# Blocks of four time steps in the S5 recurrence of a hybrid decoder step, with the order of the front rewritten

## The chip, the cores and the metric

One Trainium2 chip, one core. The metric is the device time of one execution in microseconds (us); lower is better. A run is compared by the median of its executions.

## The reference, cut to what matters

One layer for 256 prompt tokens and 8 sample tokens (264 columns in all), width 1024, float32:

- RMSNorm, then one projection `xn @ w_in` whose columns are split into q (8 heads of 64), k and v (2 heads of 64 each) and u (512 columns, 32 groups of 16).
- Sliding-window attention (window 128, ALiBi, sinks) on q, k, v; the samples attend to a cache of 128 positions.
- The S5 part on u, 32 groups with 64 complex states each:

```
lam_bar = exp(lam * step)
b_bar   = ((lam_bar - 1) / lam) * b          # 64 x 16 per group
x[t]    = lam_bar * x[t-1] + b_bar @ u[t]    # 256 steps, complex, diagonal
y[t]    = Re(c @ x[t]) + d * u[t]            # 16 per group
y       = gelu(y);  y = y * sigmoid(y @ w_glu + b_glu)
```

  The last state of the prompt and the next state of each sample are outputs too.
- Both halves are normed, concatenated and go through `w_out`; then a router, the top 4 of 32 experts (12 MB of weights each), a gated embedding and a final norm.

## The kernel before, in words

Everything is transposed: features on the partitions, tokens along the free axis. Each engine has its own program, and they meet by counting semaphores (`Z["name"]`). There is no scheduler: the order of the work is the order of the calls in each engine's program.

- SP (`sp`, L340 to L376) issues all large loads in one queue: w_in, w_glu, w_out and small things first, then the cache (behind `q_ps` 6, the six projections for q, k and v), the up-projection slabs of the first expert (eight of 1 MB each), and its down slabs behind `mix_ps` (the output projection).
- TensorE (PE) first turns and norms the tokens (L492 to L505). `project_u` (L511) makes the four 128-row tiles of u, 8 matmuls each. The 2048 complex states are 16 tiles of 128 (two groups each). For tile i, `drive(i)` (L556) multiplies b_bar by u for all 256 steps: one matmul for the real and one for the imaginary part, weights 32x128, 256 columns. `read_out(i)` (L591) multiplies c by the states of tile i: four matmuls, weights 128x32, 256 columns. A loop over i interleaves drive(i+1), read_out(i) and pieces of the rest, from the tables AT_ at the head of the file (drive(i) waits for DVE's read of tile i-2, read_out(i) for `rot_ready`, the end of scan(i)): `project_one` (L599, k, v, q), `kv_to_tokens` (L619), `scores` (L630), `p_transposes` (L664), `values` (L675), the samples' attention (L692 to L713). `drive_samples` (L565) and `read_out_samples` (L575) do the 8 samples' S5. Then the gated unit (L760), the norm's sums (L773) and the output projection (L797). Router and experts follow from L808; the experts' matmuls are L894, L908 and L925.
- VectorE (DVE) does the recurrence in `scan(i)` (L1373 to L1395): the drive is turned by a table of cosines and sines so that the decay becomes real, scanned over 256 steps twice (L1389, L1390, real and imaginary), and turned back. Before that it builds the block weights of b (L1356 to L1360). It also does the softmax pieces of the attention (`biases` L1406, `attended` L1423 to L1435).
- GpSimd (POOL) makes the two tables of tile i by one complex product (L278 to L283) and the last state (L461, L462).
- ScalarE (ACT) copies projections out of PSUM (L1098, L1117), the turned weights of b and c (L1102 to L1110), does exponentials (L1130), gelu (L1174, one instruction for all 1056 columns) and the gated unit's sigmoid (L1179).

```
for i in range(ST + 1):
    if i + 1 < ST:
        drive(i + 1)
    if i >= 1:
        read_out(i - 1)
...
    if i < 6:
        project_one(i)
```

Of the kernel before, what the change touches and what calls it, by code (L numbers as in the profile page):

```python
# [22 lines left out]
ALU = mybir.AluOpType  # L23
# [3 lines left out]
P = 128  # L27
# [11 lines left out]
ST = G // 2  # L39
NE, TOPK, FF = 32, 4, 1024  # L40
# [15 lines left out]
K_PAR = K_SBIAS + WIN + 1  # L56
K_HALF = K_PAR + 2
# [14 lines left out]
AT_KVTOK, AT_SCORES, AT_VALUES, AT_TURN = 6, (6, 9), (8, 12), (11, 15)  # L72
AT_S_SCORES, AT_S_TURN, AT_S_VALUES = 13, 15, 16
AT_SPREAD, AT_BIAS, AT_ATTENDED, AT_SCALE, AT_TURNED = 7, (7, 10), (9, 13), (10, 14), (11, 15)
AT_S_BIAS, AT_S_OWN = 14, 15

U_BANK = (0, 1, 2, 7)
# [6 lines left out]
def shape_constants():  # L84
# [11 lines left out]
    k[:, K_PAR] = (i // H) % 2 == 0  # L96
    k[:, K_PAR + 1] = (i // H) % 2 == 1
# [12 lines left out]
def hybrid_layer(nc, A, O):  # L110

    ctx = ExitStack()
    with ctx:
# [14 lines left out]
        s5_mem = up_flat[:, 6 * 2 * FF:8 * 2 * FF]  # L128
        cos_t = s5_mem[:, 0:512].rearrange("p (a t) -> p a t", a=2)
        sin_t = s5_mem[:, 512:1024].rearrange("p (a t) -> p a t", a=2)  # L130
        tmp_t = s5_mem[:, 1024:1280]
        prod_p = s5_mem[:, 1280:1792].rearrange("p (r t) -> p r t", r=2)
        z_in = s5_mem[:, 1792:2304].rearrange("p (r t) -> p r t", r=2)
        rot_c = s5_mem[:, 2304:3328].rearrange("p (a r t) -> p a r t", a=2, r=2)
# [39 lines left out]
        rot_s = part(1024).rearrange("p (a r t) -> p a r t", a=2, r=2)  # L174
        b_t = [part(512).rearrange("p (k n) -> p k n", k=4) for _ in range(2)]
        c_t = [part(512).rearrange("p (k n) -> p k n", k=4) for _ in range(3)]
        lo = [part(256).rearrange("p (a b) -> p a b", a=ST) for _ in range(2)]
        hi = [part(256).rearrange("p (a b) -> p a b", a=ST) for _ in range(2)]
        pt = part(16 * P).rearrange("p (k n) -> p k n", k=16)
        kc_t = part(NB * (WIN + 1)).rearrange("p (b n) -> p b n", b=NB)  # L180
        spread = part(NB * 72)
        pcols = part(7 * ST).rearrange("p (a b) -> p a b", a=7)
# [4 lines left out]

        u_spread = bu_s[:, 0].rearrange("p (c j) b -> p c j b", j=4)
        last = part(2 * ST).rearrange("p (r a) -> p r a", r=2)
        mini = part(2 * P)  # L190

        rows = fb[:].rearrange("p a b -> p (a b)")[:, 0:16 * P]
# [92 lines left out]
        def power_square(eng, chain, base, n_, scratch):  # L285
# [3 lines left out]
            return out  # L289

        def powers(eng, chain, tab, base, n_, scratch):

            eng.memset(tab[0][:, :, 0:1], 1.0)
            eng.memset(tab[1][:, :, 0:1], 0.0)
            for r in range(2):
# [1515 lines left out]
```

## Time and profile before

| what | value |
|---|---|
| median of 3 runs | 1346.15 us (1344.64 to 1350.28) |
| the profiled execution, its own time | 1345.19 us |
| its span | 1343.4 us |
| mean granted TensorE clock | 0.962 |
| TensorE busy | 1249.5 us, 93% of the span |
| VectorE, ScalarE, GpSimd busy | 371.6, 182.1, 98.8 us |
| first matmul of the u projections (L511) | 26.09 us |
| first matmul of the output projection (L797) | 175.93 us |
| first matmul L908 of the experts | 246.81 us |

The span is the time from the first to the last instruction of the profiled execution; its own time contains it and 1.8 us around it. The front is what lies before 175.93 us. The clock is given as a share of full speed: 1.00 is 2.4 GHz, 0.50 is 1.2 GHz. A float32 matmul is two records in the trace of TensorE, a transpose is one.

### The profile page before, as it was taken

How to read it: one execution, taken by the hardware profiler on the slowest of the kernel's cores; microseconds unless marked ns; L12 is line 12 of the kernel's file. 1: busy time of each engine (PE TensorE's matmuls, PEld its weight loads, DVE VectorE, ACT ScalarE, POOL GpSimd, SP SyncE). 2: the span in 40 equal slices, each digit the busy share in tenths (PEclk: the TensorE clock that was granted, in tenths of full speed). 3: DMA queues.
4: the chain of work that ended last, by engine and by line, in shares of the span. 5: the costliest groups of instructions: out<-in, count | busy, mean ns of one | idle time of the engine just before them, and what ended most of it. 6: DMA issues, size and time to landing. Idle time of an engine off the chain costs nothing.

```text
span 1343.4 us, 15541 instructions
## 1 busy us (share of the span) xinstructions
PE 1249.5 (93%) x5839; PEld 595.0 (44%) x5839; DVE 371.6 (28%) x700; ACT 182.1 (14%) x338; POOL 98.8 (7%) x214
## 2 busy tenths in 40 slices
PE   3997888899999999999999999999999999999875
PEld 3754665443434343434344343434344343434354
DVE  6899724112121111111221111111211211121233
ACT  2113322101010110101110101101110101100022
POOL 4665300000000000000000000000000000000000
PEclk8996998999999999999999999999999999998888
DMA  9322123597999999999999999999999999998400
GB/s 312 124 93 100 41 99 126 213 395 319 422 382 412 418 405 423 384 423 407 422 406 423 403 411 420 404 423 405 422 402 422 396 415 411 405 382 366 184 1 33
DMA packets 72238, 438.45 MB, mean 326 GB/s; under 512 B 13616, under 2 KB 16816, under 8 KB 21472
## 3 DMA queue, kind: packets, MB, share of 16 engines
q1 hardware_dynamic: 71632, 437.60, 80.2%
q10 hardware_dynamic: 576, 0.45, 0.1%
q8 instruction: 19, 0.31, 0.1%
q14 instruction: 11, 0.09, 0.0%
HBM read 436.65 MB, written 2.41 MB: 327 GB/s over the span
## 4 chain that ended last, share of the span: by engine, by line
PE 88%; DVE 6%; issue 2%; ACT 2%; DMA 0%; ACTq 0%; DVEq 0%; SPq 0%
PE ps L908 38%; PE ps L925 18%; PE ps L894 10%; PE ps L864 5%; PE ps L797 2%; PE ps L1037 2%; PE ps L511 2%; PE ps L916 2%; PE ps L591 1%; PE ps L867 1%; PE ps L556 1%; PE ps L980 1%; PE ps L934 1%; PE ps L599 1%; PE ps L760 1%
## 5 line engine op out<-in xcount | busy, mean ns | idle before, releaser
L908 PE MATMUL ps<-ring_up,region 128*64 128x512 f32 x2112 | 463.5, 597 | 2.6 <-issue 1.4
L908 PEld LDWEIGHTS ps<-ring_up,region 128*64 128x64 f32 x2112 | 163.8, 138 | 284.3 <-issue 282.4
L925 PE MATMUL ps<-ring_dn,region 128*64 128x512 f32 x1056 | 246.9, 622 | 12.4 <-issue 11.0
L1684 DVE TENSOR_SCALAR region<-ps 128x512 f32<-128x512 f32 x33 | 22.8, 692 | 716.4 <-PE ps L908 716.4
L925 PEld LDWEIGHTS ps<-ring_dn,region 128*64 128x64 f32 x1056 | 82.6, 142 | 163.6 <-issue 161.5
L894 PE MATMUL ps<-region,n_tok 128*128 128x128 f32 (+1 forms) x768 | 136.1, 307 | 0.0
L894 PEld LDWEIGHTS ps<-region,n_tok 128*128 128x128 f32 (+1 forms) x768 | 104.2, 187 | 41.2 <-issue 12.2
L1226 ACT ACTIVATE region<-region 128x512 f32<-128x512 f32 x33 | 20.8, 630 | 501.3 <-DVE region L1684 501.3
L478 POOL COPY region<-kst 128x64 f32 (+1 forms) x33 | 7.8, 238 | 990.8 <-PE ps L908 990.8
L1238 ACT ACTIVATE region<-ps 64x512 f32<-64x512 f32 x66 | 39.1, 592 | 269.9 <-PE ps L925 269.5
L864 PE MATMUL ps<-region 128*128 128x512 f32 (+1 forms) x136 | 65.9, 606 | 2.6 <-issue 1.3
L908 PE MATMUL ps<-region 128*64 128x512 f32 x264 | 62.7, 592 | 0.0
L1676 DVE TENSOR_TENSOR x_tok<-x_tok,ps 128x1024 f32<-128x1024 f32 x36 | 43.9, 1218 | 34.8 <-PE ps L864 32.6
L1662 DVE TENSOR_TENSOR region<-ps,vecs 128x512 f32<-128x512 f32 x32 | 22.1, 692 | 83.6 <-PE ps L894 83.6
L1228 ACT ACTIVATE region<-ps 128x512 f32<-128x512 f32 x33 | 19.7, 597 | 163.5 <-PE ps L916 163.5
L864 PEld LDWEIGHTS ps<-region 128*128 128x128 f32 (+1 forms) x136 | 23.2, 191 | 33.6 <-issue 32.2
L908 PEld LDWEIGHTS ps<-region 128*64 128x64 f32 x264 | 20.6, 137 | 36.0 <-issue 36.0
L797 PE MATMUL ps<-fb,ring_dn 128*128 128x264 f32 x128 | 30.3, 399 | 2.0 <-DVE fb L1493 2.0
L511 PE MATMUL ps<-fa,ring_up 128*128 128x264 f32 x96 | 25.5, 426 | 5.9 <-issue 5.9
L916 PE MATMUL ps<-kst,region 128*128 128x128 f32 x132 | 25.4, 317 | 5.7 <-DVE region L1691 5.7
L1037 PE MATMUL ps<-fb,ring_up 128*128 128x264 f32 x128 | 28.9, 387 | 0.4 <-DVE fb L1760 0.4
L916 PEld LDWEIGHTS ps<-kst,region 128*128 128x128 f32 x132 | 18.6, 208 | 21.5 <-DVE region L1691 19.6
(354 smaller groups left out, 886.7 us busy)
## 6 DMA issues: line engine op xcount, KB each, us to landing
ring_up<-in_w_up_dram SPq DMA_DIRECT2D x264, 1024.0 KB, 12.0
ring_dn<-in_w_down_dram SPq DMA_DIRECT2D x132, 1024.0 KB, 7.9
ring_up<-in_w_in_dram SPq DMA_DIRECT2D x4, 1280.0 KB, 10.0
ring_dn<-in_w_out_dram SPq DMA_DIRECT2D x1, 4096.0 KB, 25.0
ring_up<-in_w_ple_gate_dram SPq DMA_DIRECT2D x4, 1024.0 KB, 7.1
x_tok<-in_x_prompt_dram SPq DMA_DIRECT2D x2, 512.0 KB
ring_up<-in_w_glu_dram SPq DMA_DIRECT2D x1, 1024.0 KB, 15.0
region<-in_w_ple_proj_dram SPq DMA_DIRECT2D x1, 1024.0 KB
```

Of the source, the lines that this page charges most:

```text
L511: m = mm(bank(b, T), lhs(k), fa[:, k, :], start=(k == 0), stop=(k == KD - 1))
L797: m = mm(bank(o % 4, T), w_out[:, k, o * P:(o + 1) * P], fb[:, k, :], start=(k == 0), stop=(k == KD - 1))
L864: m = mm(ps[:, SHARE_B[c][half], :], weights[rows_, t0:t0 + P], outputs(half), start=True, stop=True)
L894: m = mm(ps[:, X_B[k // 4], (k % 4) * P:(k % 4 + 1) * P], n_tok[0:nt, c, k * P:(k + 1) * P], sel[0:nt, c].rearrange("p a s -> p (a s)"), s ...
L908: m = mm(ps[64 * (q % 2):64 * (q % 2) + 64, q // 2, :], xe[:, k, slots] if k < UP else one_hot, w, start=(k == 0), stop=(k == UP))
L916: m = tr(ps[:, T_B, j * P:(j + 1) * P], by_row[:, j // 2, j % 2], ident)
L925: m = mm(ps[64 * half:64 * half + 64, O_B, :], act_t[:, f % 4, 64 * (f // 4):64 * (f // 4) + 64], ring_dn[:, f, 512 * half:512 * half + 51 ...
L1037: m = mm(bank(b_, T), w_gate[:, k, o * P:(o + 1) * P], fb[:, k, :], start=(k == 0), stop=(k == KD - 1))
L1238: m = f(out_e[C * a:C * a + C, half], ps[64 * half:64 * half + 64, 4], ACT.Copy)
L1662: V.tensor_tensor(xe[:, 4 * h:4 * h + 4], ps[:, (2, 5)[h]].rearrange("p (k s) -> p k s", k=4), col(vecs[:, V_FFN + 4 * h:V_FFN + 4 * h + 4 ...
L1676: V.tensor_tensor(xh, xh, ps[0:nt, b_:b_ + 2, :], ALU.add).then_inc(Z["cmb_read"], 1)
L1684: V.tensor_scalar(g_lim, bank(0), LIMIT, None, ALU.min).then_inc(Z["g_rdy"], 1)
```

## The change

The recurrence is written for blocks of four steps, 64 blocks. With e[k] = lam_bar^k b_bar and f[j] = c lam_bar^j:

- **drive**: v[n] = sum over the four steps of e[3-s] u[4n+s]. u is laid out so that the four steps of a block are stacked on the partitions (`u_blk`, 4 x 32 rows), and the weights are 128x128 (`e_t`): one matmul for each tile and part, 64 columns.
- **carry**: states x[4n+3] = lam_bar^4 x[4n-1] + v[n], by turned scans over 64 blocks. All 8 tiles of a half lie in one scan of 512 columns, with a decay of 0 at each tile's first block (`through_blocks`, two halves).
- **readout**: y of a block's four steps = f[1..4] times the state carried in (two matmuls) plus a Toeplitz matrix of the block's own u (`intra`, one matmul), all 128x128 weights and 64 columns. The term d u sits on the diagonal of `intra` (`within_direct`).
- The matrices e and f are built on chip from powers of lam_bar: e by DVE (L1463 to L1478), turned by PE (`turn_drive`, 32 transposes, L553) and copied by ACT (L1164); f by POOL and DVE. `within_blocks` (L587) multiplies e and f into the 32x128 pieces of `intra`, which ACT and POOL lay out.
- ACT makes `u_blk` straight from PSUM with 16 copies of 32x128 for each half (L1150), and five for the samples' columns (L1155, L1156). The gelu reads PSUM in 32 pieces of 32x128 (L1246).
- `drive_samples` (L577) now has 32 matmuls, weights 32x128, 8 columns (8 matmuls, 128x128 weights, 32 columns before).
- The tables of POOL become one table for all tiles, by ACT's Sin (L1168, L1169).
- The interleaving loop is gone. Scores, values, samples and gated unit follow in a new order, and the state outputs are copied and stored earlier. SP issues w_glu after `v_ps` 3, w_out and final_g after the readout, and the first expert's slabs 0 to 4 and 6 earlier.

The core of the diff (line numbers in the text are those of the changed file for new functions):

```diff
@@ TensorE @@
-            for i in range(ST + 1):
-                if i + 1 < ST:
-                    drive(i + 1)
-                if i >= 1:
-                    read_out(i - 1)
...
+            def turn_drive(half):
+                pe.wait_ge(Z["e_bd_sb"], 2)
+                for f in range(4):
+                    r, quad = f // 2, 2 * half + f % 2
+                    n_ = 4 * half + f
+                    if n_ >= 2:
+                        pe.wait_ge(Z["e_sb"], n_ - 1)
+                    for j in range(4):
+                        m = tr(ps[:, 4 + n_ % 2, j * P:(j + 1) * P],
+                               e_bd[r][:, 4 * quad + j].rearrange("p k g h -> p (k g h)"), ident)
+                    m.then_inc(Z["e_ps"], 1)
+            def drive(half):
+                pe.wait_ge(Z["e_sb"], 4 * half + 4)
+                pe.wait_ge(Z["u_blk_sb"], half + 1)
...
+                for r in range(2):
+                    for i in range(8):
+                        m = mm(ps[:, (6, 0)[half] + r, BLOCKS * i:BLOCKS * (i + 1)], e_t[:, r, 8 * half + i],
+                               u_blk[:, 8 * half + i], start=True, stop=True)
+                m.then_inc(Z["v_ps"], 1)
+            def drive_samples():
+                pe.wait_ge(Z["us_sb"], 2)
+                for r in range(2):
+                    for i in range(ST):
+                        m = mm(ps[:, 4, (ST * r + i) * NB:(ST * r + i + 1) * NB], e_t[0:32, r, i], u_s[0:32, i],
+                               start=True, stop=True)
+                m.then_inc(Z["v_ps"], 1)
+            def within_blocks():
+                pe.wait_ge(Z["f_sb"], 2)
+                for i in range(ST):
+                    c, q = divmod(i, 4)
+                    for r in range(2):
+                        m = mm(ps[32 * q:32 * q + 32, 5, P * c:P * c + P],
+                               e_bd[r][:, i, 0].rearrange("p g h -> p (g h)"),
+                               f_bd[r][:, i, 0:STEPS].rearrange("p j g h -> p (j g h)"), start=(r == 0), stop=(r == 1))
+                m.then_inc(Z["k_ps"], 1)
+            def read_out(half):
+                pe.wait_ge(Z["x_states"], half + 1)
+                pe.wait_ge(Z["m_sb"], 2)
+                for i in range(8 * half, 8 * half + 8):
+                    out = ps[:, 2 + half, BLOCKS * (i % 8):BLOCKS * (i % 8 + 1)]
+                    for r in range(2):
+                        mm(out, f_bd[r][:, i, 1:].rearrange("p j g h -> p (j g h)"), states[:, r, i, 0:BLOCKS],
+                           start=(r == 0), stop=False)
+                    m = mm(out, intra[:, i], u_blk[:, i], start=False, stop=True)
+                m.then_inc(Z["y_rot"], 1)
...
+            project_u(0)
+            project_u(1)
+            turn_drive(0)
+            drive(0)
+            project_u(2)
+            project_u(3)
+            turn_drive(1)
+            drive(1)
+            drive_samples()
+            project_one(0)
+            project_one(1)
+            within_blocks()
+            for n_ in range(2, 6):
+                project_one(n_)
+            kv_to_tokens()
+            read_out_samples()
+            scores(0)
+            read_out(0)
+            read_out(1)
+            turn_states()
+            p_transposes(0)
+            cache_transposes(0)
+            values(0)
+            cache_transposes(1)
+            scores(1)
+            sample_scores()
+            gated_unit()
+            att_transposes(0)
+            turn_sample_probs()
+            p_transposes(1)
+            sample_values()
+            values(1)
+            ssm_sums()
+            sample_norm()
+            att_transposes(1)
+            turn_sample_outputs()
@@ ScalarE @@
+            def block_copies(half):
+                act.wait_ge(Z["u_ps"], 2 * half + 2)
+                for k in range(STEPS):
+                    for q in range(4):
+                        i0 = 8 * half + q
+                        m = f(u_blk[32 * k:32 * k + 32, i0:i0 + 5:4],
+                              ps[32 * q:32 * q + 32, 2 * half:2 * half + 2, STEPS - 1 - k:SEQ:STEPS], ACT.Copy)
+                m.then_inc(Z["u_blk_sb"], 1)
...
+            block_copies(0)
+            drive_copies(0)
+            block_copies(1)
+            drive_copies(1)
+            def unit_input():
+                for half in range(2):
+                    act.wait_ge(Z["y_rot"], half + 1)
...
+                    for t in range(STEPS):
+                        for q in range(4):
+                            f(y_t[32 * q:32 * q + 32, 2 * half:2 * half + 2, t:SEQ:STEPS],
+                              by_tile[32 * t:32 * t + 32, :, q], ACT.Gelu_apprx_tanh)
@@ VectorE @@
+            def through_blocks(half):
+                dve.wait_ge(Z["v_ps"], half + 1)
+                V.tensor_tensor(p1, v, cs, ALU.mult)
...
+                V.tensor_tensor(w[:, 0], p1[:, 0], p2[:, 1], ALU.add)
...
+                V.tensor_tensor_scan(v[:, 0], decay[:, at], w[:, 0], 0.0, ALU.mult, ALU.add)
+                chain(V.tensor_tensor_scan(v[:, 1], decay[:, at], w[:, 1], 0.0, ALU.mult, ALU.add))
```

`p1` and `p2` are 128x1024, `w[:, 0]` and each scan 128x512.

How the order moves, at three places.

TensorE before, from the first u projection: rows L511 are `project_u`, L529 and L541 the transposes of c and b, L556 `drive`, L591 `read_out`, L565 `drive_samples`, L599 `project_one`.

```order
L511 MATMUL ps<-fa,ring_up 128x264 x16
L529 MATMUL ps<-kst,region 128x128 x8
L534 MATMUL ps<-kst,fb 128x128 x2
L511 MATMUL ps<-fa,ring_up 128x264 x8
L541 MATMUL ps<-kst,region 128x128 x8
L556 MATMUL ps<-region 128x256 x2
L511 MATMUL ps<-fa,ring_up 128x264 x8
L556 MATMUL ps<-region 128x256 x2
L511 MATMUL ps<-fa,ring_up 128x264 x8
```

TensorE after, from the same place: L533 `project_u` (at the end `project_one`), L553 `turn_drive`, L568 `drive`, L577 `drive_samples`.

```order
L533 MATMUL ps<-fa,ring_up 128x264 x16
L553 MATMUL ps<-kst,ring_dn 128x128 x8
L553 MATMUL ps<-kst,ring_up 128x128 x8
L568 MATMUL ps<-final_g,ring_up 128x64 x16
L533 MATMUL ps<-fa,ring_up 128x264 x16
L553 MATMUL ps<-kst,ring_dn 128x128 x8
L553 MATMUL ps<-kst,ring_up 128x128 x8
L568 MATMUL ps<-final_g,ring_up 128x64 x16
L577 MATMUL ps<-region,ring_up 128x8 x32
L533 MATMUL ps<-fa,ring_up 128x264 x16
```

All u and v work comes before the projections for k, v and q; each half's drive stands directly behind the transposes that make its weights, and all 32 sample matmuls stand in one piece.

ScalarE after, from the first Sin to the first copy of k: L1150 and L1155 are the small copies of u, L1164 the copies of the turned e that TensorE waits for.

```order
L1168 ACTIVATE region<-region 128x1024
L1169 ACTIVATE region<-region 128x1024
L1150 ACTIVATE final_g<-ps 32x2x64 x16
L1155 ACTIVATE region<-ps 32x2x8 x4
L1156 ACTIVATE region<-ps 128x2x8
L1164 ACTIVATE ring_up<-ps 128x512 x4
L1150 ACTIVATE final_g<-ps 32x2x64 x16
L1155 ACTIVATE region<-ps 32x2x8 x4
L1156 ACTIVATE region<-ps 128x2x8
L1164 ACTIVATE ring_up<-ps 128x512 x4
```

In each half the 21 small copies stand ahead of the four large ones on ScalarE; before, four copies of 128x264 (L1098) did the same for all of u.

VectorE after, the first half of `through_blocks`, whole, which takes the place of eight runs of `scan`:

```order
L1508 TENSOR_TENSOR n_tok<-ps,region 128x1024
L1509 TENSOR_TENSOR n_tok<-ps,region 128x1024
L1510 TENSOR_TENSOR region<-n_tok 128x512
L1511 TENSOR_TENSOR region<-n_tok 128x512
L1514 SCALAR_TENSOR_TENSOR ps<-ring_dn,region 128x512
L1515 SCALAR_TENSOR_TENSOR ps<-ring_dn,region 128x512
L1516 TENSOR_TENSOR n_tok<-ps,region 128x1024
L1517 TENSOR_TENSOR n_tok<-ps,region 128x1024
```

Eight tiles now pass in ten instructions of this kind; before, each tile took eight (L1382 to L1395).

## Rows read from the trace of the kernel before

**Rows 1.** The page: busy time of the engines, and the chain that ended last, by engine.
```profile
PE 1249.5 (93%) x5839; PEld 595.0 (44%) x5839; DVE 371.6 (28%) x700; ACT 182.1 (14%) x338; POOL 98.8 (7%) x214
...
PE 88%; DVE 6%; issue 2%; ACT 2%; DMA 0%; ACTq 0%; DVEq 0%; SPq 0%
```

**Rows 2.** Windows: stretch, length, busy PE PEld DVE ACT POOL, clock, DMA share, GB/s.
```profile
26.10:175.90 149.80, 129.36 (x722) 85.94 (x723) 124.99 (x264) 38.27 (x91) 78.91 (x144) 0.91 0.31 117
36.40:103.70 67.30, 61.21 (x415) 39.47 (x413) 59.73 (x111) 9.78 (x25) 41.88 (x72) 1.00 0.31 110
103.70:117.30 13.60, 10.76 (x36) 7.46 (x36) 12.62 (x24) 6.86 (x19) 9.19 (x16) 0.50 0.37 157
124.10:131.00 6.90, 6.90 (x18) 2.93 (x16) 6.55 (x12) 4.14 (x17) 0.07 (x1) 0.51 0.00 0
264.00:267.50 3.50, 0.66 (x6) 0.48 (x4) 2.67 (x4) 0.63 (x1) 0.24 (x1) 1.00 1.01 426
267.50:274.30 6.80, 6.11 (x17) 1.79 (x17) 0.00 (x0) 0.60 (x1) 0.00 (x0) 0.50 0.80 317
```

**Rows 3.** Timeline of PE, 26 to 60 us: start, length, line, shapes, count, idle before.
```profile
26.09 10.26 PE L511 MATMUL ps<-fa,ring_up 128*128 128x264 f32 x32 [5.89 <-issue]
36.19 1.04 PE L529 MATMUL ps<-kst,region 128*128 128x128 f32 x8
37.07 0.38 PE L534 MATMUL ps<-kst,fb 128*128 128x128 f32 x2
...
43.06 1.13 PE L556 MATMUL ps<-region 32*128 32x256 f32 x4 [1.17 <-ACT region L1110]
44.12 3.83 PE L511 MATMUL ps<-fa,ring_up 128*128 128x264 f32 x16
...
53.74 1.05 PE L591 MATMUL ps<-ring_up,region 128*32 128x256 f32 x4
...
55.59 1.97 PE L565 MATMUL ps<-region 128*128 128x32 f32 x16
57.39 2.92 PE L511 MATMUL ps<-fa,ring_up 128*128 128x264 f32 x12
```

**Rows 4.** Groups of PE, 20 to 176 us: shapes, count, busy us, mean ns.
```profile
L599 PE MATMUL ps<-fa,ring_up 128*64 128x264 f32 x128 | 15.1, 389 | 0.0
...
L575 PE MATMUL ps<-region 128*32 128x8 f32 x64 | 1.1, 179 | 0.0
```

**Rows 5.** Timeline of PE, 105 to 142 us.
```profile
105.86 1.97 PE L664 MATMUL ps<-kst,n_tok 128*128 128x128 f32 x8 [6.04 <-ACT small L1132]
108.51 3.67 PE L675 MATMUL ps<-kv_tok,region 128*128 128x64 f32 x16 [0.69 <-ACT region L1140]
112.12 2.07 PE L556 MATMUL ps<-region 32*128 32x256 f32 x4
...
138.18 2.00 PE L675 MATMUL ps<-kv_tok,region 128*128 128x64 f32 x16 [0.69 <-ACT region L1140]
...
141.89 1.13 PE L556 MATMUL ps<-region 32*128 32x256 f32 x4
```

**Rows 6.** DVE's line L1390 alone: ns of the shortest, median and longest.
```profile
L1390 DVE TENSOR_TENSOR_SCAN ps<-region,ring_up x16: 672/912/1161, 47.0 to 153.5; 128x256 f32<-128x256 f32 x16
```

**Rows 7.** Groups of DVE, 0 to 176 us: count, busy us, mean ns.
```profile
L1360 DVE TENSOR_TENSOR region<-ring_up 64x256 f32<-64x256 f32 x4 | 2.7, 680 | 0.1
...
L1357 DVE TENSOR_TENSOR ring_up<-region 128x256 f32<-128x256 f32 x2 | 1.8, 895 | 0.0
```

**Rows 8.** Groups of ACT, 0 to 176 us: shapes, count, busy us, mean ns, idle.
```profile
L1174 ACT ACTIVATE region<-region 128x1056 f32<-128x1056 f32 x1 | 1.1, 1083 | 6.3 <-DVEq L1555 6.3
...
L1106 ACT ACTIVATE region<-ps 128x256 f32<-128x256 f32 x1 | 0.4, 403 | 0.0
L1094 ACT ACTIVATE region<-ps 128x112 f32<-128x112 f32 x1 | 0.3, 264 | 5.0 <-PE ps L505 5.0
```

**Rows 9.** Timeline of PE, 140 to 182 us: the first matmuls of the output projection.
```profile
175.93 6.30 PE L797 MATMUL ps<-fb,ring_dn 128*128 128x264 f32 x21 [1.95 <-DVE fb L1493]
```

More of the change, by code:

```diff
@@ L39 @@
 ST = G // 2
+STEPS = 4
+BLOCKS = SEQ // STEPS
 NE, TOPK, FF = 32, 4, 1024
@@ L457, in last_state @@
[L457 to L469 removed]
+            for r in range(2):
+                nc.gpsimd.memset(e_bd[r], 0.0).then_inc(Z["zeroed"], 1)
@@ L472, in _ @@
+            pool.wait_ge(Z["k_rdy"], 2)
+            pool.wait_ge(Z["zeroed"], 5)
+            for k in range(STEPS):
+                for q in range(2):
+                    chain(nc.gpsimd.tensor_copy(*lay(k, q)))
+            nc.gpsimd.nop().then_inc(Z["m_sb"], 1)
             pool.wait_ge(Z["region_free"], 1)
@@ L723, in turn_sample_outputs, with gated_unit @@
                 tr(ps[:, 4, 0:64], s_o[:].rearrange("p a d -> p (a d)"), ident[0:64, 0:64]).then_inc(Z["s_otps"], 1)
+            def gated_unit():
+                pe.wait_ge(ld_wglu, 16)
+                pe.wait_ge(Z["gelu"], 1)
+                pe.wait_ge(Z["state_sb"], 1)
+                for c in range(KM):
+                    for k in range(KM):
+                        m = mm(bank(c, T), w_glu[:, k, c * P:(c + 1) * P], y_t[:, k, :], start=(k == 0), stop=(k == KM - 1))
+                    m.then_inc(Z["glu_ps"], 1)
@@ L1353, in _, with wide @@
-            t1, t2 = (prod_p[:, r].rearrange("p (a h) -> p a h", h=H) for r in range(2))
-            for r, (f0, f1, op) in enumerate(((fr, fi, ALU.subtract), (fi, fr, ALU.add))):
-                V.tensor_tensor(t1, b_raw[:, 0], f0, ALU.mult)
-                chain(V.tensor_tensor(t2, b_raw[:, 1], f1, ALU.mult))
+            ramp = n_flat[:, 0:2048]
+            def wide(a, n_, **dims):
+                return ramp[:, 1024 * a:1024 * a + n_]
+            one = [lam[:, r, 0] for r in range(2)]
@@ new lines, in _ @@
+            two = [lam[:, r, 1] for r in range(2)]
+            chain(V.tensor_copy(lam[:, :, 0], pcols[:, 1:3]))
+            complex_product(V.tensor_tensor, chain, two, one, one, [wide(a, ST) for a in range(2)])
+            complex_product(V.tensor_tensor, chain, [lam[:, r, 2:4] for r in range(2)],
+                            [x.unsqueeze(1).to_broadcast([P, 2, ST]) for x in two], [lam[:, r, 0:2] for r in range(2)],
+                            [wide(a, 2 * ST).rearrange("p (j i) -> p j i", j=2) for a in range(2)])
@@ new lines, in _ @@
+            V.engine_nop().then_inc(Z["s5_sb"], 1)
+            dve.wait_ge(ld_b, 32)
+            dve.wait_ge(Z["norm_ps"], 6)
+            fr, fi = col(pcols[:, 3], H), col(pcols[:, 4], H)
+            bq = [wide(0, 1024)[:, 256 * a:256 * a + 256].rearrange("p (i h) -> p i h", i=ST) for a in range(4)]
+            V.tensor_tensor(bq[0], b_raw[:, 0], fr, ALU.mult)
+            V.tensor_tensor(bq[1], b_raw[:, 1], fi, ALU.mult)
+            V.tensor_tensor(bq[2], b_raw[:, 1], fr, ALU.mult)
+            chain(V.tensor_tensor(bq[3], b_raw[:, 0], fi, ALU.mult))
```

668 lines of the change are left out of this document (323 added, 345 removed).

## The prediction

> **What bounds the kernel now.** I read the page first. TensorE is busy for 93% of the span and makes 88% of the chain that ended last; VectorE makes 6% [rows 1]. The change touches only what lies before the output projection, which starts at 175.93 us [rows 9]. So the question is when that start comes; behind it nothing changes but the clock level at which the output projection is met. Then I read windows: from 26.1 to 175.9 us TensorE is busy for 129.4 us of 149.8, 86%, and VectorE for 125.0 [rows 2]. VectorE is full too, but from 36.4 to 103.7 us TensorE is busy for 61.2 us of 67.3: it hardly waits for the scans. A front with light VectorE gives back at most the 20.4 us in which TensorE idles. What counts is TensorE's own work, its new waits and its clock.
>
> The same windows show the clock. It was 1.00 from 36.4 to 103.7 us; from 103.7 to 117.3 it was 0.50, after a stretch that ends in an idle of 6.04 us [rows 2, 5]. It fell again before 124.1. Later, a stretch from 264.0 to 267.5 with only 0.66 us of matmuls was followed by 0.50 to 274.3, though TensorE was busy for 6.11 of those 6.80 us [rows 2]. [...]
>
> **What TensorE sheds (at full clock).** The transposes of c and b, 8 at L529 and 8 at L541: 8 take 36.19 to 37.07, 0.88 us, so 1.8 us. Sixteen drives, each 43.06 to 44.12: 1.06 x 16 = 17.0. Sixteen readouts, each 53.74 to 55.59: 1.85 x 16 = 29.6. The sample drive, 55.59 to 57.39: 1.8 [rows 3]. Together 50.2 us.
>
> **What it takes on.** 32 transposes of e at 0.88 for 8: 3.5. Drives: 32 matmuls with 128x128 weights and 64 columns; the 16 of L675 (32 records and two more) take 138.18 to 141.89, 0.232 each [rows 5], so 7.4. Readouts: 48 of the same, 11.1. The 32 sample matmuls (32x128 weights, 8 columns) have no row of their own. The 8 of L565, 128x128 weights and 32 columns, take 0.225 each [rows 3]; the floor is the 1.1 us that the 32 narrow ones of L575 take in all [rows 4], the ceiling the 0.53 of a drive matmul, 17 us. I take 0.225, since the weights have the same 128 columns: 7.2. `within_blocks`, 32 matmuls in four column groups: between 1.1 (all side by side) and 7.4 (none); as L599's pairs go, 0.236 each (15.1 us for 64) [rows 4], halved for 128 columns instead of 264, I take 3.7 as a cautious middle. c's new small matmuls fall into the 5.89 us in which TensorE waits for w_in [rows 3] and cost nothing. Sum 32.9: **TensorE sheds 17.3 us.**
>
> **The waits.** Now TensorE idles for 20.4 us of the stretch. New ones:
>
> - After the first two u projections (end about 36.3 us) TensorE wants e. VectorE, free of the powers, starts on it at about 27 us: 6 products of 256 columns, then 4 of 768 and 4 half-height strided ones of 768, beside GpSimd's 1024-wide ones. By L1357 (0.895 for 256, beside GpSimd) and L1360 (0.680 for 64x256 strided) [rows 7] the wide ones would be 2.7 and 2.0; a wide one alone should be nearer to 0.9. Together 9 to 22 us, I take 15: ready at 42, a wait of 6 us (0 to 12).
> - In each half the 21 small copies stand ahead of the copies of e on ScalarE. A copy of 128x112 takes 0.264 and one of 128x256 0.403 [rows 8], so one of 128 columns 0.2 to 0.27, in all 4 to 5.5 us. In the first half the wait for e hides them; in the second TensorE can do 8 transposes (0.9 us) and waits about 4 (2 to 6).
> - The gelu: one instruction of 1.08 us becomes 32 at 0.2 to 0.27, 6.4 to 8.6 us. Scores, values and sample scores cover some 5; wait 3 (0 to 6).
> - The norm's sums wait for values(1), VectorE's `attended`, the sigmoids' products and ScalarE's table loads and queued state stores: 6 us (3 to 8).
> - Turns of PSUM banks and the last pieces before the output projection: 8, where such waits now make 10 of the 20.4.
>
> That makes 27 us against 20.4: **+6.6**. w_glu, w_out and the cache come late but have over 20 us of cover each, and their queue is otherwise idle; I cost them at nothing.
>
> **The clock.** Before, the two slow stretches and the one up to 32 us hold 10.8 + 6.9 us of busy time [rows 2] and 6 of the 10.3 us of L511 [rows 3]: 23.7, half of it lost, 11.8. After, the first stays (3). The wait for e lets the clock fall; transposes, drive(0) and part of the next projections, some 16 us at half clock, lose 8. The wait in turn_drive(1) lets it fall again. Behind it stand drive(1) and 32 sample matmuls of 8 columns each, the emptiest stretch of all; at half clock 8 matmuls of L675 took 108.51 to 112.12, 0.45 each instead of 0.232 [rows 5], so these two lose 7.4 + 7.2, and the projection after them 1.7 until the clock is back: 16.3. The last waits lose 1.7. Sum 29.0: **+17.2**.
>
> The Trainium skill, TensorE: Matmul & The Clock Gate, section LDWEIGHTS, says that a load costs its columns divided by 1.2 in ns, whatever the rows and without a term for the granted clock. By that the sample matmuls, two loads each, would take 6.8 us at either level and the sum would be lower by about 7 us. The rows of L675 doubled at half clock, with weights of the same 128 columns, so I go by the rows.
>
> **Sum.** -17.3 + 6.6 + 17.2 = +6.5, to 182.4 us for the start of the output projection. Its first matmuls meet half clock as before (the clock fell there too), so this carries through: 1345.19 + 6.5 = 1351.7 by the profiled execution. The median of the runs is 0.96 above it: **1353 us**. About 0.5% (6.7 us) is what a measurement of this kernel can tell from no change.
>
> **The rivals.**
>
> *The clock holds (faster).* The deciding point is the wait in turn_drive(1), with the samples behind it. If ScalarE is through with its small copies early enough (0.17 us each), TensorE meets the samples at full clock; with 128-column loads back to back the array may count as active. Then only the falls at 26, 36 and before the gated unit stay: 3 + 8 + 1.7 against 11.8, and waits shorter by 2. -17.3 + 4.6 + 0.9 = -11.8, 1334 us; if the wait for e is short too, 8 less, 1326. For it: from 36.4 to 103.7 us the clock held for 67 us through many small waits [rows 2]. Against it: 0.66 us of work in 3.5 let it fall, and eight columns for each load of weights is as thin a stream as there is. Chance 0.32.
>
> *The build is the bound (much slower).* VectorE's work on e and f meets GpSimd's wide products. L1390 takes 0.672 alone and up to 1.161 us beside GpSimd [rows 6]. If every instruction of e is stretched so, e comes at 49 us, the wait is 12, and f and the Toeplitz pieces are late for the readout as well (3 more): +9 on the sum, 1362. The Trainium skill, SBUF — State Buffer, section Terms, says that the pair of ports shared by the two engines is locked for a whole instruction and that the loser fully blocks. By that each of VectorE's two-input instructions could wait out a whole GpSimd product of 1024 columns; the trace shows an addition of 0.49 us at most, with GpSimd's products 256 columns wide; what one of 1024 columns adds, no row shows. Chance 0.18.
>
> *The samples keep their price (no change).* If the 64 loads of weights, not the matmuls, set the pace of the sample drive, and if a load does not slow with the granted clock, the 7.2 us lost there at half clock are not lost: -0.7, 1345. Against it, the pairs of L675 are loads with few columns too, and they doubled. This is what the page's formula above would make of the whole. Chance 0.15.
>
> *The forecast* has 0.35.
>
> **Range and chances.** The bounds of the waits (about 6 either way) and the rival that is faster reach from 1326 to 1364; leaving out the ends, 1332 to 1364. The forecast's own range is 1347 to 1359. Faster by over 0.5% (below 1339.4): most of the first rival, 0.31. Slower by over 0.5% (above 1352.9): half of the forecast (0.18), the whole of the build rival (0.18), and 0.06 for stalls that no row before shows, 0.42. Within: the rest of the forecast and most of the third rival, 0.27.
>
> **What would show it.** In the profile after: TensorE's groups for the drives (32 matmuls, 7.4 us if at full clock, 14.8 at half), the readouts (11.1) and the samples (7.2 or 14.4); an idle of about 6 us before the first transposes of e, released by VectorE's build, of about 4 in the second set, released by ScalarE, of 3 before the gated unit and 6 before the norm's sums. VectorE's busy time should fall by about 50 us. The granted clock between 57 and 90 us decides between forecast and first rival: 0.5 there is the forecast, 1.0 the rival. I am wrong altogether if the output projection starts before 165 us with the clock low, for then the matmuls were mis-sized, or if anything behind 176 us changes by more than 2 us against its own start.

## The result and the profile after

The changed kernel takes 1354.78 us (median of 20 runs), the kernel before 1345.51 in runs beside it: ratio 1.0068, 95% interval 1.0057 to 1.0079. It is slower by 0.7%. Forecast was 1353 us, slower. Only one execution of each kernel has a trace, so how much of the 9.3 us between the medians arises where is read from one pair.

The profiled execution has a span of 1351.8 us against 1343.4, 8.4 more. Windows of it over the front, with columns as in [rows 2]:

```profile
26.60:181.50 154.90, 119.26 (x817) 100.23 (x817) 77.01 (x141) 65.43 (x178) 31.63 (x23) 0.83 0.31 118
...
40.00:46.00 6.00, 3.00 (x14) 2.63 (x15) 5.84 (x5) 3.69 (x14) 5.79 (x4) 0.52 0.00 0
46.00:60.00 14.00, 12.61 (x76) 10.88 (x74) 13.76 (x8) 2.64 (x8) 9.52 (x4) 0.96 0.00 0
66.00:74.00 8.00, 7.31 (x34) 6.90 (x32) 1.25 (x3) 0.78 (x2) 0.00 (x0) 0.50 0.01 2
74.10:87.90 13.80, 13.80 (x66) 13.78 (x65) 9.64 (x10) 0.00 (x0) 0.00 (x0) 0.50 0.00 0
87.90:97.00 9.10, 9.10 (x37) 7.27 (x40) 3.47 (x10) 0.39 (x1) 0.00 (x0) 0.81 0.34 115
```

From the first u projection to the output projection it is 154.9 us now, 149.8 before [rows 2]. TensorE is busy for 119.3 us of them, 10.1 less than before; it idles for 35.6, 15.2 more. VectorE fell from 125.0 to 77.0 us of busy time: the scans are gone as a load, but TensorE had hardly waited for them. The timeline of TensorE shows where the idle is (start, length, line, idle before):

```profile
26.57 9.04 PE L533 MATMUL ps<-fa,ring_up 128*128 128x264 f32 x32
43.00 1.97 PE L553 MATMUL ps<-kst,ring_dn 128*128 128x128 f32 x8 [7.39 <-DVEq L1480]
44.80 1.97 PE L553 MATMUL ps<-kst,ring_up 128*128 128x128 f32 x8
47.46 3.79 PE L568 MATMUL ps<-final_g,ring_up 128*128 128x64 f32 x32 [0.69 <-ACT ring_up L1164]
51.08 7.34 PE L533 MATMUL ps<-fa,ring_up 128*128 128x264 f32 x32
58.26 1.04 PE L553 MATMUL ps<-kst,ring_dn 128*128 128x128 f32 x8
64.43 1.97 PE L553 MATMUL ps<-kst,ring_up 128*128 128x128 f32 x8 [5.13 <-ACT ring_up L1164]
67.08 7.09 PE L568 MATMUL ps<-final_g,ring_up 128*128 128x64 f32 x32 [0.69 <-ACT ring_up L1164]
74.10 13.82 PE L577 MATMUL ps<-region,ring_up 32*128 32x8 f32 x64
87.85 9.13 PE L533 MATMUL ps<-fa,ring_up 128*128 128x264 f32 x32
```

and later, another answer of the same view:

```profile
147.29 10.11 PE L764 MATMUL ps<-region,ring_up 128*128 128x264 f32 x32 [9.53 <-issue]
...
162.69 3.79 PE L705 MATMUL ps<-kv_tok,region 128*128 128x64 f32 x32
173.40 3.72 PE L771 MATMUL ps<-region,kst 128*128 128x264 f32 x8 [6.93 <-ACT region L1290]
...
181.48 24.32 PE L832 MATMUL ps<-fb,ring_dn 128*128 128x264 f32 x96 [1.96 <-DVE fb L1631]
...
242.22 8.41 PE L929 MATMUL ps<-region,n_tok 128*128 128x128 f32 x48
251.41 8.78 PE L943 MATMUL ps<-ring_up,region 128*64 128x512 f32 x32 [0.78 <-DVE region L1781]
```

Four waits carry it: 7.4 us for e, 5.1 inside `turn_drive(1)`, 9.5 before the gated unit, 6.9 before the norm's sums. The output projection starts at 181.48, 5.55 us later than before [rows 9]; the experts' L943 starts 4.6 us later (251.41 against 246.81): the first 96 records of the output projection took 24.3 us instead of 23.0, but the router met the full clock and took 3.8 instead of 5.7. The rest of the 8.4 us arises at the end: from L943 to the last combine nothing differs, but in the last combine (L864 before, L899 after) the clock fell to half. Groups of TensorE in the last 25 us of the experts, before and after:

```profile
L864 PE MATMUL ps<-region 64*128 64x512 f32 x8 | 3.9, 611 | 1.3 <-ACT region L1232 1.3
...
L867 PE MATMUL ps<-region 64*64 64x512 f32 x4 | 1.1, 614 | 0.0
```
```profile
L899 PE MATMUL ps<-region 64*128 64x512 f32 x8 | 6.8, 998 | 1.3 <-ACT region L1329 1.3
L902 PE MATMUL ps<-region 64*64 64x512 f32 x4 | 2.0, 1084 | 0.0
```

That is 3.8 us. It belongs to single executions rather than to the change: nothing of that code was changed, and of the twelve traces of the changed kernel and its variants five met half clock there and seven did not. Single executions vary by more than that: 1348.6 to 1361.1 us after.

The rows of ScalarE, VectorE and GpSimd that bear on the waits, groups and lines of the changed kernel (L1246 is the gelu, L1150 the copies of u, L1475 a product of e on VectorE, L439 an instruction with two inputs on GpSimd):

```profile
L1246 ACT ACTIVATE region<-ps 32x128 f32<-32x128 f32 x32 | 12.4, 388 | 0.4
L1150 ACT ACTIVATE final_g<-ps 32x128 f32<-32x128 f32 x32 | 8.6, 268 | 11.4 <-PE ps L533 11.1
```
```profile
32.94 3.10 DVE L1475 TENSOR_TENSOR n_tok<-region 128x768 f32<-128x768 f32 x1
...
39.61 1.14 DVE L1475 TENSOR_TENSOR n_tok<-region 128x768 f32<-128x768 f32 x1
```
```profile
32.44 2.79 POOL L439 TENSOR_TENSOR region<-region 128x1024 f32<-128x1024 f32 x1
```

### The profile page after: what moved, and what is told of

Same layout as the page of the kernel before. It is cut to its first block, busy times and chain, and to the rows that moved or that the text cites. A ratio compares the mean times of both kernels' runs of the same rounds, so it can differ in the third digit from the quotient of the medians.

```text
span 1351.8 us, 15552 instructions
## 1 busy us (share of the span) xinstructions
PE 1245.0 (92%) x5966; PEld 612.6 (45%) x5966; DVE 327.2 (24%) x553; ACT 209.9 (16%) x426; POOL 55.1 (4%) x70
## 4 chain that ended last, share of the span: by engine, by line
PE 89%; DVE 5%; issue 2%; ACT 2%; DMA 0%; ACTq 0%; DVEq 0%
PE ps L943 38%; PE ps L960 18%; PE ps L929 10%; PE ps L899 5%; PE ps L832 2%; PE ps L1072 2%; PE ps L951 2%; PE ps L902 1%; PE ps L533 1%; PE ps L628 1%; PE ps L577 1%; PE ps L568 1%; PE ps L764 1%; PE ps L1015 1%; PE ps L969 1%
## 5 line engine op out<-in xcount | busy, mean ns | idle before, releaser
L943 PE MATMUL ps<-ring_up,region 128*64 128x512 f32 x2112 | 463.5, 597 | 2.6 <-issue 1.4
L943 PEld LDWEIGHTS ps<-ring_up,region 128*64 128x64 f32 x2112 | 164.1, 138 | 284.0 <-issue 282.1
L899 PE MATMUL ps<-region 128*128 128x512 f32 (+1 forms) x136 | 68.7, 629 | 2.6 <-issue 1.3
L943 PE MATMUL ps<-region 128*64 128x512 f32 x264 | 62.7, 592 | 0.0
L899 PEld LDWEIGHTS ps<-region 128*128 128x128 f32 (+1 forms) x136 | 23.9, 196 | 35.1 <-issue 33.8
L943 PEld LDWEIGHTS ps<-region 128*64 128x64 f32 x264 | 20.6, 137 | 36.0 <-issue 36.0
L832 PEld LDWEIGHTS ps<-fb,ring_dn 128*128 128x128 f32 x128 | 26.0, 205 | 7.0 <-issue 2.1
```

The source lines that it names most:

```text
L832: m = mm(bank(o % 4, T), w_out[:, k, o * P:(o + 1) * P], fb[:, k, :], start=(k == 0), stop=(k == KD - 1))
L899: m = mm(ps[:, SHARE_B[c][half], :], weights[rows_, t0:t0 + P], outputs(half), start=True, stop=True)
L943: m = mm(ps[64 * (q % 2):64 * (q % 2) + 64, q // 2, :], xe[:, k, slots] if k < UP else one_hot, w, start=(k == 0), stop=(k == UP))
```

## The experiments

The theory after the first reading (A): the waits make the clock fall, and what stands behind them pays. Its rival (B): the 32 sample matmuls, 8 columns for each load of 128, bring the clock down or keep it down by themselves, whatever is ahead of them. Beside these, the wait before the gated unit was three times as long as forecast, and its cause had to be found. All ratios are to the kernel before, of runs on the same chip; for the changed kernel it is 1.0068 (1.0057 to 1.0079). Starts and durations are those of the one profiled execution of each kernel.

### The samples' drive later

```diff
-            drive_samples()
             project_one(0)
             project_one(1)
+            drive_samples()
```

> The changed kernel with one move: drive_samples stands behind project_one(0) and project_one(1) instead of ahead of them. Theory A (the samples cost 13.8 us because they meet the half clock that the wait in turn_drive(1) left): the two projections take part of the half clock instead (about 11 us instead of 9.1), the 32 sample matmuls then take 7 us, the output projection starts 4 to 6 us earlier, near 176. Theory B (a stream of 8 columns for each load of 128 columns makes the clock fall or keeps it down by itself): the samples take 7 us or more but the clock falls within or behind them, within_blocks and the next projections are slower, and nothing or less than 3 us is gained.

Measured: 1353.77 us, ratio 1.0039 (1.0012 to 1.0065); output projection at 178.15, 3.3 us earlier. The samples took 9.3 us. Windows: the projections ahead of them, their first part, their end.

```profile
78.00:82.00 4.00, 4.00 (x19) 3.42 (x18) 3.96 (x4) 0.39 (x1) 0.00 (x0) 1.00 0.00 0
83.00:87.00 4.00, 4.00 (x36) 3.79 (x34) 0.99 (x2) 0.39 (x1) 0.00 (x0) 1.00 0.00 0
89.00:93.00 4.00, 4.00 (x29) 3.98 (x33) 0.37 (x2) 0.00 (x0) 0.00 (x0) 0.50 0.00 0
```

They met the full clock (from 78.0 us on), and it fell under them, at 88.2 us, 5 us after they began, with TensorE busy for all of the time and no wait near. That is B, in one execution. But they took 9.3 us instead of 13.8, so what was ahead of them counts too, as A says; the 3.3 us lie between the two expectations. By the ratios this kernel can't be told from the changed one.

### The wait ahead of them filled

```diff
                     n_ = 4 * half + f
+                    if n_ == 6:
+                        for _ in range(5):
+                            mm(ps[:, 0, 0:512], ident, w_in[:, 0, 0:512], start=True, stop=True)
                     if n_ >= 2:
```

> The changed kernel with five matmuls of 128x128 weights and 512 columns added in the 5.1 us wait inside turn_drive(1), into a PSUM bank that drive(1) overwrites; nothing else changes. Theory A (the idle there makes the clock fall, and the fall is what drive(1) and the samples pay): drive(1) takes 3.7 instead of 7.1 us, the samples 7 instead of 13.8, the output projection starts 8 to 12 us earlier. Theory B (the samples' stream itself is too thin): drive(1) is fast, the samples fall to half clock within a few us and what follows is slow, gain 3 to 6 us.

Measured: 1351.56 us, ratio 1.0044 (1.0016 to 1.0072), again not to be told from the changed kernel; output projection at 183.71, 2.2 us later than in the changed kernel (there was a second fall in this execution: its first drive took 4.9 us and the u projections behind it 9.6; from the start of the second set of transposes on, it is 1.0 us shorter than the changed kernel). Windows, the added matmuls first:

```profile
62.00:66.00 4.00, 4.00 (x14) 2.05 (x13) 3.96 (x4) 3.84 (x15) 0.00 (x0) 1.00 0.00 0
66.00:70.00 4.00, 2.46 (x15) 1.37 (x13) 1.26 (x3) 3.09 (x10) 0.00 (x0) 1.00 0.00 0
71.00:75.00 4.00, 4.00 (x20) 4.00 (x20) 0.00 (x0) 0.00 (x0) 0.00 (x0) 0.50 0.00 0
76.00:94.00 18.00, 18.00 (x74) 17.05 (x75) 13.02 (x20) 0.00 (x0) 0.00 (x0) 0.50 0.14 52
```

The clock outlasted the wait, as A says, but fell at about 70 us, 0.7 us into the drive, behind 4 us in which TensorE was busy for 2.5 us (the end of the added matmuls, 4 transposes, the start of the drive). It then stayed at half through the drive (6.4 us) and all samples. Filling the wait put the fall off and gained nothing clear. Since the clock had fallen before the samples began, this run does not decide between A and B; neither expectation came true.

### Nearly no samples

```diff
-                    for i in range(ST):
+                    for i in range(1):
```

The kernel leaves out the samples' drive for 15 of the 16 tiles.

> The changed kernel with 2 of the 32 sample matmuls (the samples' states are not computed for the other tiles). Theory A: 13.0 of the 13.8 us go, the half clock behind it moves onto the projections, which lose up to 3 us more, so the output projection starts 10 to 13 us earlier. Theory B (the samples keep the clock down): the projections are faster than now as well, 7.5 instead of 9.1 us, and the gain is 13 us or more.

Measured: 1341.68 us, ratio 0.9956 (0.9935 to 0.9978); output projection at 169.00, 12.5 us earlier. The drive ahead was still at half clock (7.09 us) and the projections behind took 10.05 us instead of 9.13, as A has it. The half clock ended at 79.9 us, against 91.4 in the changed kernel, so the samples also kept it down, as B has it. The fall in the wait is what drive(1) pays for; the samples are an expense of their own, and without them the change would be a gain.

### The samples packed as before the change

Four tiles on a block diagonal, 8 matmuls of 128x128 weights and 32 columns; their weights from 32 small matmuls.

```diff
+                    for i in range(ST):
+                        c, q = divmod(i, 4)
+                        m = mm(ps[32 * q:32 * q + 32, 4 + r, c * P:(c + 1) * P],
+                               e_bd[r][:, i, 0].rearrange("p g h -> p (g h)"), ident, start=True, stop=True)
...
-                    for i in range(ST):
-                        m = mm(ps[:, 4, (ST * r + i) * NB:(ST * r + i + 1) * NB], e_t[0:32, r, i], u_s[0:32, i],
+                    for c in range(4):
+                        m = mm(ps[:, 4, (4 * r + c) * 32:(4 * r + c + 1) * 32], b_t[r][:, c],
```

> The changed kernel with the samples' drive packed as it was before the change: 8 matmuls of 128x128 weights and 32 columns, the four tiles' inputs on a block diagonal. Their weights are made by 32 small matmuls against the identity (128x32 weights, like within_blocks, 2 us) and two copies on ScalarE. Same result. Theory now (the thin stream of 32 sample matmuls costs 13.8 us, and keeps the clock down by itself): 13.8 us become 2 us plus 2 us at full or 4 plus 4 at half clock, the output projection starts 6 to 10 us earlier, near 173. Rival (drive(1) alone, and the wait ahead of it, hold the clock down; something else then meets the half clock): the next projections take 10 us or more instead of 9.1, under 5 us gained.

Measured: 1340.65 us, ratio 0.9955 (0.9934 to 0.9976); output projection at 172.51, 9.0 us earlier. Timeline:

```profile
70.55 1.94 PE L580 MATMUL ps<-kst,ring_dn 128*32 128x128 f32 x32
72.26 1.94 PE L580 MATMUL ps<-kst,ring_up 128*32 128x128 f32 x32
74.12 3.79 PE L570 MATMUL ps<-final_g,ring_up 128*128 128x64 f32 x32
77.75 1.92 PE L590 MATMUL ps<-region 128*128 128x32 f32 x16
79.51 7.37 PE L535 MATMUL ps<-fa,ring_up 128*128 128x264 f32 x32
```

The samples cost 3.6 + 1.8 us instead of 13.8, and drive(1) is back at full clock (3.8 us). The small matmuls that make the weights (L580), four column groups side by side, now stand between the wait and the drive and took the half clock themselves: 3.6 us, where the same 32 took 1.9 at full clock in the run of all edits below. The clock was back at 74.2 us. That it came back because of them is argued, not shown. This one edit turns the change from 0.7% slower into 0.5% faster.

### The gelu in two instructions

```diff
-                    for t in range(STEPS):
-                        for q in range(4):
-                            f(y_t[32 * q:32 * q + 32, 2 * half:2 * half + 2, t:SEQ:STEPS],
-                              by_tile[32 * t:32 * t + 32, :, q], ACT.Gelu_apprx_tanh)
+                    f(y_t[:, 2 * half:2 * half + 2, 0:SEQ], ps[:, 2 + half].rearrange("p (c n) -> p c n", c=2),
+                      ACT.Gelu_apprx_tanh)
```

This kernel and the next leave out the putting in order of the steps within y.

> The changed kernel with the gelu in two instructions of 128x512 in place of the 32 pieces (the order of the steps within y is not restored, so y is another one). Theory A (the 12.8 us of pieces are the wait of 9.5 us before the gated unit, and the half clock behind it): the wait is gone, the gated unit takes 7.4 instead of 10.1 us, and up to 12 us go there; some of it comes back as waits on the attention's second half, whose exponentials stand behind the gelu on ScalarE. Output projection 8 to 12 us earlier, time 1343 to 1347. Rival (the w_glu load or the state copies hold the gated unit): the wait stays above 5 us.

Measured: 1340.57 us, ratio 0.9962 (0.9949 to 0.9976). In the profiled execution sample_scores ends and the gated unit starts at once, without a wait, in 7.39 us:

```profile
140.83 1.99 PE L731 MATMUL ps<-region 128*64 128x129 f32 x16
142.75 7.39 PE L764 MATMUL ps<-region,ring_up 128*128 128x264 f32 x32
...
166.68 3.94 PE L771 MATMUL ps<-region,kst 128*128 128x264 f32 x8 [6.84 <-ACT region L1287]
```

From the start of L731 to the output projection it is 34.5 us instead of 45.7: 11.2 us, and only the waits around the attention's second half stay. So the pieces were the wait of 9.5 us, and the rival (w_glu, state copies) falls. (The start of the output projection itself, 175.29, also carries a first half that was 5 us slower than in the profile shown above.)

### The gelu pieces written side by side

```diff
-                            f(y_t[32 * q:32 * q + 32, 2 * half:2 * half + 2, t:SEQ:STEPS],
+                            f(y_t[32 * q:32 * q + 32, 2 * half:2 * half + 2, BLOCKS * t:BLOCKS * (t + 1)],
```

> The changed kernel with the same 32 gelu pieces of 32x128, written side by side instead of every fourth element (the order within y is not restored). The pieces took 0.388 us each, the copies of u of the same size, which read every fourth element and write side by side, 0.268. If the strided write costs, a piece falls to 0.27 us and the wait before the gated unit from 9.5 to about 5.7; if the gelu itself does, it stays at 0.39.

Measured, a single run: 1345.75 us, too few for a ratio, and the group of ScalarE:

```profile
L1246 ACT ACTIVATE region<-ps 32x128 f32<-32x128 f32 x32 | 8.6, 269 | 0.4
```

It is the write to every fourth element, 0.119 us for each piece of 128 columns, not the gelu. The wait before the gated unit fell to 5.72 us; the gated unit still took 10.1 us, so the clock did not gain by it.

### The gelu's first half earlier

```diff
             exps(0)
+            unit_input(0)
             p_copies(0)
             state_copies()
             cache_copies()
-            unit_input()
+            unit_input(1)
```

> The changed kernel with the first half of the gelu pieces moved ahead of p_copies(0) on ScalarE, where it idles for 4.8 us. Same result. The first 16 pieces take 6.4 us from about 125, p_copies(0) is 2.5 us late, TensorE's values(0) with it; the second 16 end at about 142 instead of 147, so the wait before the gated unit falls from 9.5 to 4 to 5 us. Output projection 3 to 5 us earlier. Rival: the later waits (the norm's sums) take it back, under 1 us gained.

Measured: 1350.35 us, ratio 1.0027 (1.0000 to 1.0054). The profiled execution was one with a long first fall (drive(0) 7.09 us), so stretches within it are compared: from scores(0) (L660) to the output projection it is 62.4 us instead of 65.9. The wait before the gated unit went from 9.5 to 0.8 us and the unit ran at full clock; a wait of 3.25 us before values(0) and one of 1.97 before att_transposes came in their place, and the first of these cost a fall of the clock. 3.5 us gained, within the 3 to 5 expected, but by another way: a larger gain (the wait was to be 4 to 5 us) and a loss that was not expected.

### The u projections first

```diff
             project_u(1)
-            turn_drive(0)
-            drive(0)
             project_u(2)
             project_u(3)
+            turn_drive(0)
+            drive(0)
             turn_drive(1)
...
             block_copies(0)
-            drive_copies(0)
             block_copies(1)
+            drive_copies(0)
             drive_copies(1)
```

> The changed kernel with all four u projections ahead of the first turn_drive, and on ScalarE both block_copies ahead of the drive_copies. Same result. TensorE's 7.4 us wait for e is filled with the 7.3 us of projections, and the 5.1 us wait inside turn_drive(1) goes, since the small copies are done by then; what comes is a wait of up to 5 us before the first drive_copies. Drive(1) would start at 60 instead of 67 us, the samples at 64 instead of 74 and at full clock (7 instead of 13.8 us). Then the scans bind: through_blocks(0) can't start before VectorE has its table at 57.5 us. Output projection 10 to 17 us earlier, time 1338 to 1345. Rival: the wait before drive_copies makes the clock fall as the old ones did, drive and samples stay at half clock, gain under 6 us.

Measured: 1344.52 us, ratio 0.9987 (0.9971 to 1.0004); output projection at 170.86, 10.6 us earlier. The wait for e shrank to 0.39 us and the one in turn_drive(1) went, but 4.51 us came inside turn_drive(0). The samples started at 65.8 at full clock, which was to give 7 us; it fell at 67.5, and they took 12.3:

```profile
62.00:66.00 4.00, 3.91 (x34) 3.85 (x34) 3.93 (x5) 0.04 (x1) 0.00 (x0) 1.00 0.02 4
68.00:80.00 12.00, 12.00 (x53) 11.56 (x53) 11.55 (x17) 0.00 (x0) 0.00 (x0) 0.50 0.03 8
```

Only 1.7 us of samples lie ahead of this fall, so it is no second proof of B: what stood ahead (transposes and a drive, with short gaps) may have had its part.

### Both orders

> e5_u_first and e6_gelu_early together, same result. If the two losses are independent, their gains add: output projection 13 to 20 us earlier than in the changed kernel, 161 to 168 us, time 1335 to 1342, faster than the kernel before by 0.3 to 0.8%.

The two edits above together. Measured: 1340.27 us, ratio 0.9946 (0.9923 to 0.9969); the projection started at 172.79, outside the expected window, and the time is inside. The samples took 13.8 us again, but here the clock was already down when they began at 68.50: it fell at about 66.3, inside drive(1).

```profile
66.50:68.50 2.00, 2.00 (x10) 1.88 (x10) 1.93 (x4) 0.00 (x0) 0.00 (x0) 0.50 0.00 0
```

So the clock can also fall in this place without a sample matmul. What stands ahead there (transposes and a drive with short gaps) is a possible second cause; only e1 has the samples away from it.

### All of it

> Packed samples, the u projections first, the gelu's first half early, and the gelu pieces written side by side (y kept with the four steps apart, put in order by VectorE's product behind the sigmoid). Same result. If the gains add: output projection at 172.8 (e7) less 8 for the samples and 3 to 4 for the pieces, 160 to 163 us; time 1328 to 1334, faster than the kernel before by about 1%.

Both orders, packed samples, and pieces written side by side, with VectorE's product putting the steps in order:

```diff
+                V.tensor_tensor(fb[:, 4 + c, 0:SEQ].rearrange("p (b t) -> p t b", t=STEPS),
+                                y_t[:, c, 0:SEQ].rearrange("p (t b) -> p t b", t=STEPS),
+                                glu_s[:, c % 2, 0:SEQ].rearrange("p (t b) -> p t b", t=STEPS), ALU.mult)
```

Measured: 1324.11 us, ratio 0.9823 (0.9795 to 0.9851). It beats both kernels, by more than the 1328 to 1334 expected: it is 1.8% faster than the one before. The output projection starts at 154.87:

```profile
67.94 1.92 PE L590 MATMUL ps<-region 128*128 128x32 f32 x16
69.70 7.37 PE L535 MATMUL ps<-fa,ring_up 128*128 128x264 f32 x32
...
112.55 2.00 PE L718 MATMUL ps<-kv_tok,region 128*128 128x64 f32 x16 [1.28 <-ACT region L1233]
...
120.54 7.39 PE L777 MATMUL ps<-region,ring_up 128*128 128x264 f32 x32
...
154.87 24.38 PE L846 MATMUL ps<-fb,ring_dn 128*128 128x264 f32 x96 [1.95 <-DVE fb L1650]
```

The output projection came before the 160 to 163 expected of a sum of the parts. The clock stayed up from about 61 to 139 us, without any of the falls that the parts still had there; that this is the reason is argued, not shown. What is left are the 5.1 us inside the first turn_drive and 7.7 before the norm's sums.

### All of it, the gelu in one piece

> e10_all with the gelu's two halves together again, where the change has them. 32 pieces at 0.27 us are 8.6 us from about 115; the wait before the gated unit is 5 to 6 us and the clock falls there, so 3 to 5 us slower than e10_all, unless the 3.25 us wait that the early half puts before values(0) costs as much through the clock; then they are equal.

Measured: 1332.41 us (4 runs), ratio 0.9882 (0.9848 to 0.9916); output projection at 161.53, 6.7 us later than with the gelu split. The median is 8.3 us above that of the run before, where 3 to 5 were expected. The wait is 5.72 us, the gated unit takes 10.0 us, and nothing comes back elsewhere. Splitting the gelu is worth more once its pieces are short: values(0) then waits 1.3 us instead of 3.3.

## Why the prediction was right, and where it was not

The sum gave +6.5 at the output projection, measured 5.55; the time 1353 against 1354.8. The mechanism, TensorE's own work shed and given back by new waits and the clock, is the one seen. Its terms:

- **The work.** Forecast -17.3, measured about -19.5 (the busy time fell by 10.1 us although the clock added 9.4, below). Drives 3.6 us for 16 at full clock (forecast 3.7), readouts 116.7 to 127.5, 10.8 (11.1), samples 13.8 at half clock (14.4): right. `within_blocks` took 1.95 instead of 3.7, since all four column groups ran side by side.
- **The waits.** Forecast +6.6, measured +15.2. For e 7.4 (6), turn_drive(1) 5.1 (4), norm's sums 6.9 (6): right. The gelu: 9.5 instead of 3, the term that was mis-sized. Of its 6.5 us, 3.8 are the price of one piece, 0.388 us against 0.2 to 0.27; I had priced it by copies that write side by side, and at 0.269 the wait is 5.72 (e2). The other 2.7 are cover that was not there: TensorE had nothing left 3.6 us after the first piece began (137.8 against 134.2), where I had counted some 5. In e3, with two instructions for the 32, no wait is left.
- **The clock.** Forecast +17.2, measured +9.4: half of the busy time at half clock, 21.2 us after against 11.8 before. In the first u projections 1.7 us were lost (3 forecast): only 8 of their 32 records lie in the first 3.4 us, though the window shows 1.00, for the trace of this execution has no granted clock before 30.0 us. The fall behind the wait for e was over at 47.0 us, at a price of about 2 us instead of 8. From 64.1 to 91.4 us 13.1 were lost where I had 16.3. That difference is an error of the sum: I charged drive(1) with 7.4 us, which is the price of both drives; its own 16 matmuls lost 3.4. Without this error the sum would have been +2.8 and the forecast 1349 us. The last waits lost 4.5 instead of 1.7, 2.8 of them in the gated unit.
- **Spread.** In three other executions with the same order up to there (drive(0) at 7.1 us in e3, e6 and e9) the long fall behind the wait for e did come; it depends on the execution, which is where much of the spread of 1348.6 to 1361.1 us should come from (argued, not shown).
- **Errors that cancelled.** The waits were 8.6 us more than forecast, the clock 7.8 and the work 2.2 less; the first u projection also began 0.5 us later. The time was closer than the steps deserved, and that is luck. Of the 8.4 us between the two profiled executions, 3.8 are the last combine, which no term had.
- **A step that was right for a reason that holds in part.** I laid the samples' half clock to the wait ahead of them alone. e1 shows that under a stream of 8-column matmuls the clock falls with no wait near, and e4 that it comes back 11.5 us earlier without them; e8 shows that filling the wait gains nothing clear. e5 and e7 show falls within 1.7 us of samples and without any, so what part the drives and transposes ahead have stays open. In none of the eight traces with the 32 sample matmuls did they run at full clock throughout, as the rival "the clock holds" wanted.
- **The Trainium skill**, TensorE: Matmul & The Clock Gate, section LDWEIGHTS, gave no term for the granted clock, hence 6.8 us for the samples at either level. They took 13.8 at half clock, and 0.22 us each where the clock was up (83 to 87 us in e1, 36 records in 4 us), 7.1 for 32: the trace agrees at full clock and not at half, where the measurement decides.
- **The build rival.** The Trainium skill, SBUF — State Buffer, section Terms, has a lock for whole instructions on the ports that VectorE and GpSimd share. The first L1475 above agrees: it took 3.10 us and ended 0.8 us after GpSimd's L439, and the second took 1.14 beside GpSimd's copies. Not every instruction was held, though: beside GpSimd's L438 (3.04 us from 29.31) three of VectorE's 256-column instructions took 0.41 to 0.43. Of the eight wide instructions of e one was hit in full and another in part (L1474, 1.66 against 0.96), so e came at 43 and not at 49. Two instructions of f took 3.05 and 2.93 us beside GpSimd's, and TensorE did not wait for them.
- Behind the output projection I had asked for under 2 us of difference, and called more than that a sign of being wrong. It was -1 to L943 and +3.8 at the last combine, so the sign appeared in this pair of executions. What it showed is the clock at one place, which the traces of the variants meet or miss, and not a mechanism of the change.

## What to carry to other kernels

Where one engine is busy for nine tenths, count that engine's work first, and then ask for each piece of it how full its stream is: a short piece of thin matmuls (few columns for each load of weights) costs by its number of matmuls, and twice that when it runs at half clock. Here 8 matmuls of 1.8 us had become 32 of 13.8. Pack such pieces (e9 gained 9.0 us at the output projection). When a layout change turns one instruction into many, price the small one with its real strides on the writing side.

## What the runs showed that was not expected

- TensorE at 100% busy in the trace lost the full clock (e1: 1.00 at 83 to 87, 0.50 at 89 to 93) on matmuls of 32x128 weights and 8 columns; the readouts with 128x128 weights and 64 columns kept it for 10.8 us. It is one execution.
- A ScalarE write to every fourth float costs 0.12 us on 128 columns (0.388 against 0.269); reading PSUM at that stride costs nothing that shows (0.268).
- 32 matmuls with 128x32 weights and 128 columns, in four column groups, take 1.95 us (`within_blocks`), 0.061 each.
- The same order can meet a short or a long fall of the clock: the one that began in the wait for e ended at 47.0 us in the changed kernel, and at 57.1 in e9 and 59.0 in e6. The changed kernel spreads by 12.5 us in 20 runs, the one before by 6.6; that the falls make the difference is not shown.
